# Value projection head by head between the steps of prompt attention; queries and keys rotated inside their own projections

## What was changed

It splits the phase of keys and values in two. VectorE rotates query and key tiles one tile behind their evacuation, in one unrolled loop over both. Only the first head's value tile is multiplied before attention. The others are multiplied in pieces between attention's steps, one head ahead, into banks 6 and 7; VectorE scales each into a temporary, TensorE turns it in six transposes back into the same banks, ScalarE copies it to `vtok`. Key rows are turned in the first three steps, copied to `vtok` by both engines, and stored from there before values come in. The attention outputs move to bank 5, and the turned probabilities to bank 4 alone. The value stores go out in three groups of heads (4, 3 and 1), and five page slots are filled in another order and later.

```diff
+        V_PARTS = {-1: ((0, 0, 3),), 0: ((0, 3, DT), (1, 0, 2)), 1: ((1, 2, DT),)}
+        def v_at(g):
+            return [(h, g - step(h, 0)) for h in range(1, HD) if -1 <= g - step(h, 0) <= 2]
+        def split_at(g):
+            return [h for h in range(2, HD) if g == step(h - 1, 1)]
+        V_STORES = ((0, 4), (4, 3), (7, 1))
...
-        SLOTS = [i % 5 for i in range(13)] + [3, 4, 0]
+        SLOTS = [3, 0, 1, 2, 4] * 3 + [3]
...  TensorE
-            pair(p_kv, (xn, xn))
-            end(pe, pe_stage)
+            pair(p_k, (xn, xn))
+            def v_part(h, half, k0, k1):
+                if half == 0 and k0 == 0:
+                    pe.wait_ge(lo_done[h % 2], p_v.before + h // 2 + 1)
+                    if h >= 1:
+                        more(pe, vtok_ready, h)
+                cols = slice(half * H2, half * H2 + H2)
+                for k in range(k0, k1):
+                    for a, (w, x) in enumerate(((w_hi, xn_hi), (w_hi, xn_lo), (w_lo, xn_hi))):
+                        mm = pe.matmul(ps[:, 6 + half, 0:H2], w[h % 2][:, k, :], x[:, k, cols],
+                                       start=k == 0 and a == 0, stop=k == DT - 1 and a == 2)
+                if half == 1 and k1 == DT:
+                    mm.then_inc(mm_done[h % 2], 1)
+            def v_rows(h):
+                pe.wait_ge(evac[h % 2], p_v.ev0 + h // 2 + 1)
+                if h == 0:
+                    ring_done(pe, kr(5))
+                for blk, (t0, nt) in enumerate(BLOCKS):
+                    c0 = 128 * (blk % 4)
+                    mm = transpose(ps[0:nt, 6 + blk // 4, c0:c0 + 128], t2[h % 2][:, t0:t0 + nt], 128)
+                mm.then_inc(vt_full.sem, 1)
+            def k_rows(i):
+                t0, nt = BLOCKS[i]
+                b = krows_bank(i)
+                if i >= 2:
+                    ring_done(pe, kr(i - 2))
+                elif i == 1:
+                    pe.wait_ge(evac[0], p_v.ev0 + 1)
+                for f in range(DT):
+                    mm = transpose(ps[0:nt, b + f // 4, 128 * (f % 4):128 * (f % 4) + 128], qkv[:, DT + f, t0:t0 + nt], 128)
+                mm.then_inc(ring_full, 1)
+            def between(g):
+                if g < 3:
+                    k_rows(2 * g)
+                    k_rows(2 * g + 1)
+                if g == 3:
+                    v_rows(0)
+                for h, n in v_at(g):
+                    if n == 2:
+                        v_rows(h)
+                        continue
+                    for half, k0, k1 in V_PARTS[n]:
+                        v_part(h, half, k0, k1)
+            v_part(0, 0, 0, DT)
+            v_part(0, 1, 0, DT)
             pe.wait_ge(rot_ready, 2 * DT)
...  (the ring of 12 blocks of eight transposes goes)
             for g in range(G + 4):
                 if g < G:
                     scores(g)
                 if 3 <= g < G + 3:
                     transposed(g - 3)
+                between(g)
                 if g >= 4:
                     output(g - 4)
...  ScalarE
+            def v_copy(h):
+                more(act, vt_full, h + 1)
+                if h == 0:
+                    act.wait_ge(st_k, 16 * len(BLOCKS))
+                cols = slice(128 * h, 128 * h + 128)
+                copy(vtok[:, 0:4, cols], ps[:, 6, :].rearrange("p (b n) -> p b n", b=4))
+                copy(vtok[0:32, 4:6, cols], ps[0:32, 7, 0:256].rearrange("p (b n) -> p b n", b=2)).then_inc(vtok_ready.sem, 1)
             for g in range(G + 5):
+                if g >= 5:
+                    o_copy(g - 5)
                 if 3 <= g < G + 3:
                     at_copy(g - 3)
-                if g >= 5:
-                    o_copy(g - 5)
+                if g == 4:
+                    v_copy(0)
+                for h, n in v_at(g - 1):
+                    if n == 2:
+                        v_copy(h)
                 if g < G:
...                  # the exponential of step g, as before
+                if g < 3:
+                    i = 2 * g + 1
+                    nt = BLOCKS[i][1]
+                    act.wait_ge(ring_full, kr(i) + 1)
+                    copy(vtok[0:nt, i, :], wide(krows_bank(i), nt, D)).then_inc(ring_act, 1)
+                for h in split_at(g):
+                    split_hi(act, p_v, h // 2, h % 2)
...  VectorE
+            def v_out(h):
+                v.wait_ge(mm_done[h % 2], p_v.before + h // 2 + 1)
+                if h >= 2:
+                    more(v, vt_full, h - 1)
+                v.tensor_tensor(tok(t2[h % 2]), two(6), tok(rn), ALU.mult).then_inc(evac[h % 2], 1)
+            v_out(0)
             for g, (h, i) in enumerate(ITEMS):
+                for h_, n in v_at(g):
+                    if n == 2:
+                        v_out(h_)
                 v.wait_ge(s_full, g + 1)
...                  # the maximum of step g, the combination of step g - 1
+                if g < 3:
+                    i_ = 2 * g
+                    nt = BLOCKS[i_][1]
+                    v.wait_ge(ring_full, kr(i_) + 1)
+                    v.tensor_copy(vtok[0:nt, i_, :], wide(krows_bank(i_), nt, D)).then_inc(ring_dve, 1)
+                for h_ in split_at(g):
+                    split_lo(v, p_v, h_ // 2, h_ % 2)
```

More of the change, by code:

```diff
@@ L159, in build @@
         mlw = at("mlw", [128, 3, 2 * HM, DHM], f32, slots)
-        kout = at("kout", [128, 2, D], f32, slots)
         h_hi = at("h_hi", [128, FT, T], f32r, R)
@@ L250, in build @@
         assert 8 * NP_ * 4 + HD * 32 * 4 <= TB4
-        tails = at("tails", [128, 2, 5, 64], f32, slots + 24576)
-        ident_m = at("ident_m", [128, 128], bf16, slots + 24576 + 2560)
-        neg_m = at("neg_m", [128, 128], bf16, slots + 24576 + 2560 + 512)
+        gaps = [slots + 4 * KD * 512 + DT * 512, slots + 5 * KD * 512 + DT * 512]
+        tails = [at(f"tails{i}", [128, 5, 64], f32, gaps[i]) for i in range(2)]
+        ident_m = at("ident_m", [128, 128], bf16, gaps[0] + 1280)
+        neg_m = at("neg_m", [128, 128], bf16, gaps[1] + 1280)
+        assert 1280 + 256 <= (KD - DT) * 512
         Qh = at("Qh", [128, NB, HD, 8], f32, R - 256 - 3 * T * 4 + 4 * (PAST + NS) * 4)
@@ L393, in build @@
         p_q = two_tiles("q", DT // 2, win, OFF_QKV, NMETA)
-        p_kv = two_tiles("kv", DT, win, OFF_QKV + D)
+        p_k = two_tiles("k", DT // 2, win, OFF_QKV + D)
+        p_v = two_tiles("v", DT // 2, win, OFF_QKV + 2 * D)
         p_wo = two_tiles("wo", DT // 2, ins["w_out"][0], 0, NMETA)
@@ L397, in build @@
         p_b = Phase("pb", DT, DT, (win, ins["w_proj_b"][0]), 128, (OFF_GB, 0), c0=NMETA)
-        order = [up1, down1, p_xm, p_om, p_a, p_q, p_kv, p_b, p_wo, up2, down2]
+        order = [up1, down1, p_xm, p_om, p_a, p_q, p_k, p_v, p_b, p_wo, up2, down2]
         panels = evs = los = 1
@@ L481, in loop @@
             body(n - 1, *((p.next, 0) if p.next is not None and not late(p.next) else (None, 0)))
-        STAGES = ["load", "project", "states", "heads", "om", "a_qkv", "rotary", "attend", "sample"]
+        STAGES = ["load", "project", "states", "heads", "om", "a_qkv", "sample"]
         def begin(eng, name):
@@ L491, in end, with kr, krows_bank @@
             eng.drain().then_inc(s, 1)
-        ROTARY = [(kind, i) for i in range(6) for kind in ("k", "v")]
-        def ropes(n):
-            return (0, 1) if n == 0 else (n + 1,) if n + 1 < 2 * DT else ()
+        def kr(i):
+            return first_job["rotary"] + i
+        def krows_bank(i):
+            return 4 + 2 * (i % 2)
         PROJECT = ([("v", i) for i in range(6)] + [("cv", 0), ("g", 0)] + [("k", i) for i in range(DT)]
@@ L506, in build @@
             "project": [{"v": "a", "cv": "a", "g": "d", "k": "a", "kt": "d", "q": "a"}[kind] for kind, _ in PROJECT],
-            "rotary": ["d" if kind == "k" else "a" for kind, _ in ROTARY],
+            "rotary": ["d", "a"] * 3,
         }
@@ L572, in build @@
         st_n = sem("st_n")
-        st_k = [sem(f"st_k{i}") for i in range(2)]
+        st_k = sem("st_k")
         st_c = [sem(f"st_c{i}") for i in range(2)]
@@ L599, in build @@
         wt_ready, we_ready, om_gated = sem("wt_ready"), sem("we_ready"), sem("om_gated")
+        vt_full, vtok_ready = Again(we_ready, HM), Again(bm_ready, HM)
         sc_full, p_ready, num_full, sqh_ready = sem("sc_full"), sem("p_ready"), sem("num_full"), sem("sqh_ready")
@@ L675, in build, with step @@
         G = len(ITEMS)
+        def step(h, i):
+            return ITEMS.index((h, i))
+        V_PARTS = {-1: ((0, 0, 3),), 0: ((0, 3, DT), (1, 0, 2)), 1: ((1, 2, DT),)}
[4 more added lines that the diff above has]
+        V_STORES = ((0, 4), (4, 3), (7, 1))
         def heads_done(g):
@@ L863, in _ @@
             sp.dma_start(trig[:, :, :], const_ap[:, C_COS:C_ALL].rearrange("p (c t) -> p c t", c=2)).then_inc(in_mv, 16)
-            stream(p_q)
             def exchange(i):
-                first, t = (p_q, i) if i < DT else (p_kv, i - DT)
+                first, t = (p_q, i) if i < DT else (p_k, i - DT)
```

(111 more changed lines are left out.)

## What the kernel has to compute

```python
qd = partial_rope(qd.reshape(B, T, NH_D, 2, DH_D), pos)      # 8 heads, two maps of 64
kd = partial_rope(kd.reshape(B, T, NH_D, 2, DH_D), pos)      # returned as k_prompt / k_sample
vd = vd.reshape(B, T, NH_D, DV_D)                            # 128 wide; returned as v_prompt / v_sample
s = jnp.einsum("bqhmd,bkhmd->bhmqk", q, k) * (DH_D ** -0.5)  # causal
p = jax.nn.softmax(s, axis=-1)
a = p[:, :, 0] - lam * p[:, :, 1]
o = jnp.einsum("bhqk,bkhv->bqhv", a, v)
```

## The kernel as it stood

| what | before |
| --- | --- |
| time of three runs, us | 1628.07, 1630.4, 1628.73 |
| span of the profiled execution, us | 1626.4 |
| TensorE busy (products) | 1580.3 us, 97% |
| VectorE busy | 1012.2 us, 62% |
| ScalarE busy | 686.9 us, 42% |
| mean granted TensorE clock | 0.995 |
| TensorE's share of the chain that ended last | 85% |

### Profiler output for the unedited kernel

The page is one execution under the profiler, slowest core; times in us unless marked ns, Lnnn a source line. Parts: engine busy times, 40 slices in busy tenths (PEclk is TensorE's granted clock), DMA queues, the critical chain, the costliest instruction groups (busy, mean ns, idle before and its releaser), DMA issues.

```text
span 1626.4 us, 29982 instructions
## 1 busy us (share of the span) xinstructions
PE 1580.3 (97%) x12306; PEld 1497.2 (92%) x12306; DVE 1012.2 (62%) x1659; ACT 686.9 (42%) x1125; POOL 4.5 (0%) x20
## 2 busy tenths in 40 slices
PE   8999999999999989999999999999999999999997
PEld 8899999999988668999999976779998999999997
DVE  6988888333872443543337679674458988887333
ACT  6555556221332433622211247573246555555222
POOL 0000000000000000000000000000000000000000
PEclk9999999999999999999999999999999999999999
DMA  5233323332322750333333350453232333323321
GB/s 150 78 104 104 104 83 94 89 90 62 82 78 70 257 181 24 89 91 83 99 96 97 81 191 27 164 201 91 78 91 78 105 105 104 102 81 108 89 78 68
DMA packets 246829, 164.64 MB, mean 101 GB/s; under 512 B 8350, under 2 KB 229779, under 8 KB 246714
## 3 DMA queue, kind: packets, MB, share of 16 engines
q1 hardware_dynamic: 246424, 162.46, 34.3%
q10 hardware_dynamic: 290, 0.57, 0.1%
HBM read 145.43 MB, written 16.42 MB: 100 GB/s over the span
## 4 chain that ended last, share of the span: by engine, by line
PE 85%; DVE 7%; ACT 3%; issue 2%; DMA 2%; SPq 1%; DVEq 0%; ACTq 0%
PE ps L459 41%; PE ps L982 25%; PE ps L938 3%; PE ps L1331 2%; PE ps L1295 1%; PE ps L1531 1%; PE ps L1482 1%; PE ps L1125 1%; PE ps L1174 1%; PE ps L1601 1%; PE ps L1380 1%; PE ps L442 1%; DVE small L3140 1%; PE ps L1645 1%; DMA Cb<-in_state_C 1%
## 5 line engine op out<-in xcount | busy, mean ns | idle before, releaser
L426 ACT ACTIVATE w_hi<-raw 128x1024 fp32r<-128x1024 f32 (+1 forms) x110 | 126.7, 1153 | 413.1 <-PE ps L459 396.6
L459 PE MATMUL ps<-xn_hi,w_hi 128*128 128x272 f32 (+1 forms) x848 | 245.7, 290 | 0.7 <-issue 0.7
L459 PE MATMUL ps<-xn_hi,w_lo 128*128 128x272 f32 (+1 forms) x848 | 246.1, 290 | 0.0
L459 PE MATMUL ps<-xn_lo,w_hi 128*128 128x272 f32 (+1 forms) x848 | 245.1, 289 | 0.0
L430 DVE TENSOR_TENSOR w_lo<-raw,w_hi 128x1024 fp32r<-128x1024 f32 (+1 forms) x110 | 147.3, 1340 | 155.7 <-ACT w_hi L426 155.6
L459 PE MATMUL ps<-h_hi,w_hi 128*128 128x280 f32 (+1 forms) x572 | 166.0, 290 | 0.0
L459 PE MATMUL ps<-h_hi,w_lo 128*128 128x280 f32 (+1 forms) x572 | 165.8, 290 | 0.0
L459 PE MATMUL ps<-h_lo,w_hi 128*128 128x280 f32 (+1 forms) x572 | 165.2, 289 | 0.0
L459 PEld LDWEIGHTS ps<-xn_hi,w_hi 128*128 128x128 f32 x848 | 159.9, 189 | 1.3 <-issue 1.3
L459 PEld LDWEIGHTS ps<-xn_hi,w_lo 128*128 128x128 f32 x848 | 159.8, 188 | 0.0
L459 PEld LDWEIGHTS ps<-xn_lo,w_hi 128*128 128x128 f32 x848 | 159.3, 188 | 0.0
(11 more groups left out here) (508 smaller groups left out, 3884.7 us busy)
## 6 DMA issues: line engine op xcount, KB each, us to landing
raw<-in_w_in SPq DMA_DIRECT2D x55, 512.0 KB, 3.7
rawg<-in_ffn_w_gate SPq DMA_DIRECT2D x44, 512.0 KB, 4.0
rawu<-in_ffn_w_up SPq DMA_DIRECT2D x44, 512.0 KB, 5.2
raw<-in_ffn_w_down SPq DMA_DIRECT2D x32, 704.0 KB, 4.6
Cb<-in_state_C SPq DMA_DIRECT2D x32, 256.0 KB, 4.0
out<-Cb SPq DMA_DIRECT2D x32, 256.0 KB, 3.2
pages<-in_cache_k SPq DMA_DIRECT2D x16, 512.0 KB, 4.3
pages<-in_cache_v SPq DMA_DIRECT2D x16, 512.0 KB, 4.8
```

Of the source, the lines that this page charges most:

```text
L426: act.activation(w_hi[s][:, 0:p.nk, :], raw[s][:, 0:p.nk, :], ACT.Copy).then_inc(hi_done[s], 1)
L459: mm = pe.matmul(ps[:, bank + half, 0:p.half], w[s][:, k, :], x[:, i, cols], start=first and k == 0 and a == 0, stop=last and k == p.nk - ...
```

## Expected

The prediction took TensorE to set the pace where the change acts. From 1628.7 us it subtracted a 3 us gain from filled idle time and added 7 us of waits: 1632.7, predicted as 1632.5 us, range 1623 to 1639.

## Measured

The kernel now needs 0.59% more time.

The changed kernel took 1637.45 us, the median of 4 runs (1636.0 to 1640.24), against 1628.4 us before (1627.63 to 1630.4): a ratio of 1.0059, with a 95% interval of 1.0047 to 1.0071. It is 9 us slower. The profiled execution spans 1635.5 us, before 1626.4.

A forecast was written before the change was run, and what follows sets the result against it.

The forecast's parts named there:

- The forecast that it gets slightly slower, by that wait: Attention heads 1, 2, 3, 5, 6: TensorE stands some 1.4 us each for ScalarE's value copy, 7 us; total 1632.7 us.
- a step to spare: Heads 0 and 4 of attention: one step more than the others, so no wait for the value copy counted there.
- The gain of 3 us that was to stand against it: Turning stage, attention's start and heads: about 4.6 us of TensorE idle time filled, some 1.6 us given back at the start.
- About 4.6 us of idle time: TensorE idle time to win: 1.1 us in the turning stage, 1.4 at attention's start, 0.3 in each of seven heads.
- 1.6 us given back: Attention's new start: key rows pass through the value buffer, so the first value copy waits for all six key stores.
- The named way to the other side: Heads: ScalarE early enough, or slack in TensorE's queue, waits only 0.3 us each; near 1626 us; faster by over 0.2%: 0.28.

## Looking back

### Why the prediction was right, and what it missed

**The main cause.** The kernel became 9 us slower because TensorE, in the heads of attention, waits for work that could have been done earlier: in five heads some 1.2 us each for ScalarE's copy of the turned values out of the two PSUM banks that the next head's value product wants, and in six heads 0.2 to 0.8 us each for VectorE's scaling of the value tile, which stands behind the split of the next weights. From the first score maximum of head 1 to that of head 7 the kernel took 8.9 us more than its added work explains. With the copy moved ahead in ScalarE's order, that stretch fell from 99.63 to 93.73 us; with the split moved one step, to 96.97; with both, to 90.92, and the time from 1637.45 us (0.59% above the kernel before) to 1630.95 (0.15% above).

**The forecast that it gets slightly slower, by that wait.** Right in direction, and right about this wait. It was put at 1.4 us in five heads, 7 us; it measured 1.2 to 1.3 us, and taking it away there gave 5.9 us. The sum came out short: 4 us of loss (7 less a gain of 3) were forecast, 9 were measured. Some 2.7 us of the difference are a second wait that the sum left out, and about 2 are the gain, of which little came (an estimate: 5.9 us, 2.7 and 1.3 for the copy of head 0 make 9.9 us of waits, 0.9 more than the loss). Head 0, which was said to have a step to spare, waited 1.3 us as well; that all six waits make 7.3 us, so near the 7, is in part luck.

**The gain of 3 us that was to stand against it.** This is the step that failed. About 4.6 us of idle time were to be filled, 2.5 of them in the old turning stage and at attention's start, and 1.6 us given back there, because the first value copy would wait for the key stores. No run shows that term: the copy started 0.28 us after the copy of probabilities ahead of it, in the changed kernel and in every experiment. The start, once moved work is taken out, got 1.7 us longer for other reasons: TensorE stands from 901.5 to 903.4 us, because VectorE's last two rotations are behind the split of a value panel (its load, of 4.15 us, is issued after an exchange), runs at a granted clock of 0.51 from 906 to 909 us, and stands another 1.3 us for the copy of head 0. With that panel loaded first, the start came back by 1.5 us; about 0.8 of it is the clock, as the kernel with copy and split moved, whose start is the same code and whose clock stayed at 1.00, was 0.8 us earlier at head 1 too (920.33 us against 921.15). And the idle time in the heads was hardly there to win: with both waits removed, a settled head takes 14.63 us where the same work side by side takes 14.75, and six heads take 90.92 against 90.66.

**What was not seen at all.** The second wait, of the value transposes for the scaling of the value tile: 2.7 us by the trace of the run with the split moved alone. Its median did not show it (1637.59 us), but its runs had a lower mean clock; at a like clock they are an estimated 2.2 us below the changed kernel. With the copy moved as well, the median fell to 1630.95 us, 3.1 below that with the copy moved alone.

**The named way to the other side**, that ScalarE runs early enough for the wait to cost 0.3 us: it did have the time, 0.90 us idle just before, but not the order.

**What stays open.** The changed kernel with the copy of heads 1 to 7 and the split moved is still 0.15% above the kernel before (0.03% to 0.27%). Its profiled run spans 1626.1 us, level with 1626.4, but it is one of its fastest runs, at a mean clock of 0.997 where most have 0.995. The stand of 2.0 us before attention and the wait of 1.3 us for the copy of head 0 are still in it and may be the rest; no run took them away together with the two edits.

### What to carry to other kernels

Before moving work into the gaps of another stage, count the gaps in that stage: here they were 0.3 us in 8 us per head, so even a perfect weave could win little, while each new hand-over between engines cost up to 1.3 us a head. In a woven pipeline, put the copy that frees a bank at the first place in its engine's order where its data are ready, not beside the copies of the step that needs it; and look at what stands ahead of every new hand-over in each in-order queue. The Trainium skill's page "Perfetto Trace Analysis" (Optimization Strategy) says that interleaving regimes with different busiest engines may improve performance, and that a gap repeating on the engine that should be full can mean too little buffer space; here TensorE was the busiest engine in both stages, and the repeating gap of 1.2 us was one of order: a change of order removed it, with the same banks.

### What the runs showed of the hardware

In the changed kernel TensorE's granted clock was 0.51 (half speed, 1.2 of 2.4 GHz) in the stretch from 906 to 909 us, after TensorE had stood for 1.9 us and then had products for 2.07 of 2.60 us; with the stand cut to 0.9 us the clock stayed at 1.00. The profiled runs with the copy or the split moved alone had a stand of 1.9 and 1.8 us and a fall too, to 0.51 (906 to 909 us) and 0.62 (903 to 906 us). The kernel with both edits stood for 2.0 us and kept a clock of 1.00, so a stand of that length does not always bring it down:

```profile
901.00:903.40 2.40, 0.48 (x4) 0.25 (x2) 2.34 (x4) 0.00 (x0) 0.00 (x0) 1.00 1.16 323
903.40:906.00 2.60, 2.04 (x18) 1.68 (x19) 2.42 (x7) 0.13 (x1) 0.00 (x0) 1.00 0.14 33
```

What the half speed costs shows in the same eight transposes from 905.5 us on: 1.97 us in the changed kernel, 1.09 us in the kernel with both edits.
